# A hybrid decoder layer on eight cores: first loads in pieces, page gathers tied to weight units, cache copies later, activation tables loaded ahead

## The chip, the cores and the metric

The kernel runs on all 8 cores of one Trainium2 chip. The metric is the device time of the slowest core in microseconds (us), lower is better. TensorE is called PE, VectorE DVE, ScalarE ACT, GpSimd POOL and SyncE SP. Each core works for itself: no data goes from core to core.

## The reference, cut to what matters

One layer, for 512 prompt positions and 8 samples of one position each with 2048 cached positions:

```python
h = x @ w_in + b_in      # pool input u, pool gate zp, q, kv of 3 branches, branch gates gn, gate zn, 2 merge gates ga, gb
A = (pool_mix(u) * silu(z_pool)) @ w_up_pool
# NSA: compressed blocks (k and v through a small two-layer map), selected blocks (top 16 of 32, from the cache), window
o = g0 * attend(q, compress(k, v)) + g1 * attend(q, chosen_blocks(k, v)) + g2 * attend(q, window(k, v))
B = (o * silu(z_nsa)) @ w_up_nsa
y = layer_norm(ALPHA * x + (sigmoid(g_A) * A + sigmoid(g_B) * B) @ w_out)
# outputs: y, the new k/v rows of the six kinds, and the window and pool buffers moved on by one row
```

The past keys and values of a sample come from four paged caches through a page table: 16 pages of 128 positions, 128 KB each.

## The kernel before

Core c computes the outputs of 64 prompt rows and of sample c (66 rows with one row of the neighbour), but the keys and values of all 512 prompt positions. So there are two kinds of products. A **kv unit** is a tile of 128 key or value channels against all 514 columns of x: 16 steps of k, in each two banks, in each three matmuls (high weights by high x, high by low, low by high; L487 to L489), 96 matmuls in all. All other **units** (`q`, `u`, `zp`, `zn`, `ga`, `gb`, `a`, `b`, `out`) are 4 steps of k with 512 columns of weights, 12 matmuls (L502 to L504). Every unit is 1 MB of float32 weights, but for gn (192 KB) and the last two fin (512 KB).

`ORDER` lists the 115 units by hand: kv0, kv1, q0 to q4, kv2, q5 to q7, gn, kv3, u0, w1.0, u1, u2, w1.1, u3, kv4, u4 to u7, kv5, zp0 to zp3, kv6, zp4 to zp7, kv7, zn0 to zn2, kv8, w1.2, zn3, zn4, w1.3, zn5, kv9 and so on to kv11; then ga3 to ga15, gb0 to gb15, a0 to a7, b0 to b7, out0 to out11 and fin0 to fin4. The w1 units are the compressing maps; they read the gathered pages `ct` (L542). `late(n)` is the n-th unit after kv11 (late(0) is ga3, late(11) ga14, late(17) gb4, late(28) gb15, late(31) a2), `after(u, n)` the n-th after u. The attention of the prompt and of the sample is cut into stages that PE, ACT and DVE do ahead of given late units (L592 to L706).

SP loads the units in that order (`STREAM`: x in four groups of 1 MB with kv0 behind the first, kv1 behind the last, then `xo`, the 80 columns of its own rows) into a ring of 5 buffers of 1 MB, 9 at the end. It waits, in order, until the unit that held a buffer before has been used by PE (`used`, the semaphore `unit_used`, SP's L318). ACT rounds each unit into its high part (`split_hi`, L772), DVE subtracts (`split_lo`, L926), two or three units ahead, and PE waits on `lo_done`. PE turns each finished chunk of rows (L527), ACT (L797) and DVE (L1240) evacuate it; ACT (L787) and DVE (L938) evacuate a kv unit.

POOL issues everything else through its own DMA queue, in this order: constants; 16 gathers of the compressed key cache (`cmp_pages(0)`), one after the other; the copies of the two window caches (511 KB each, DRAM to DRAM) and of the state; the stores of kv0 to kv3; once w1.1 is used, 16 gathers of the compressed value cache; the stores of kv4 to kv7; the store of u, which DVE waits for in `pool_sums(0)` at unit zn2 (`u_out`, L990); mask, stores of kv8 to kv11; 16 gathers of selected keys `kT` and two window loads; a selection for the ranking (L450); 2 times 8 gathers of selected values `vS`; the constants of the norm (L458, L459). At L542 PE waits for all pages of `ct`, at L671 (late(17), late(21)) for those of `kT`, at L706 (ahead of late(31)) for those of `vS`.

After the last unit DVE computes mean and variance, ACT the root (L911), DVE and ACT and POOL the normed rows, SP stores y.

Of the kernel before, what the change touches and what calls it, by code (L numbers as in the profile page):

```python
# [100 lines left out]
STREAM = [("x", 0), ORDER[0]] + [("x", g) for g in range(1, 4)] + [ORDER[1], ("xo", 0)] + ORDER[2:]  # L101
AT = {u: n for n, u in enumerate(STREAM)}
SPLIT = [u for u in STREAM if u[0] not in RAW_KINDS]
SPLIT_NO = {u: n for n, u in enumerate(SPLIT)}
W_UNITS = [u for u in ORDER if u[0] not in RAW_KINDS]
# [3 lines left out]
def ring(order, slots, extra):  # L109
# [9 lines left out]
    for n, u in enumerate(order):  # L119
        free = [s for s, at in extra.items() if at == n] + free  # L120
        s = min(free, key=given_free)
        count[s] = count.get(s, 0) + 1
        out[u] = (s, last.get(s), count[s])
        last[s] = u
# [31 lines left out]
def build():  # L156
# [24 lines left out]
    with ExitStack() as ctx:  # L181
# [77 lines left out]
        raw_in = [sem(f"raw_in{s}") for s in range(R_LATE)]  # L259
        hi_done, lo_done, unit_used = sem("hi_done"), sem("lo_done"), sem("unit_used")  # L260
# [50 lines left out]
        def slot_in(eng, u):  # L311

            s, _, count = RAW[u]
# [45 lines left out]

        def parts(u):  # L360

            r = raw_of(u)
            if u[0] == "x":
                ks = slice(4 * u[1], 4 * u[1] + 4)
                return r.rearrange("p (k c) -> p k c", k=4), xall[:, 0, ks, :], xall[:, 1, ks, :]
# [6 lines left out]
        def _(sp):  # L372
            for n, u in enumerate(STREAM):
                slot, before, _ = RAW[u]
                if before is not None:
# [11 lines left out]
                elif slot == 8:  # L387
                    sp.wait_ge(so_kept, 1)
                sp.dma_start(raw_of(u), source(u)).then_inc(raw_in[slot], 16)
# [7 lines left out]
        def _(pool):  # L397
# [8 lines left out]
            def gather(n, dst, signal, pages=range(NPG)):  # L406
                for g in pages:
                    pool.indirect_dma_start(dst(g), None, cache_d[n], bass.IndirectOffsetOnAxis(ap=idx[:, g:g + 1], axis=0)  # L408
                                            ).then_inc(signal, 16)

            def cmp_pages(n):
                pool.dma_start(ct[:, GROUPS - 1, :, :].rearrange("p j n -> p (j n)"), pe_d[n]).then_inc(cmp_in, 16)
                gather(n, lambda g: ct[:, 2 * g:2 * g + 2, :, :].rearrange("p h j n -> p (h j n)"), cmp_in)
# [14 lines left out]
            cmp_pages(0)  # L428
# [3 lines left out]
            for t in range(4):  # L432
                store(t)
            used(pool, ("w1", 1))
            cmp_pages(1)
            for t in range(4, 8):
                store(t)
# [971 lines left out]
```

## Time and profile before

| | us |
|---|---|
| runs of the kernel before | 554.52, 562.71, 593.99 (median 562.71) |
| the profiled execution | 553.19 |
| its span on the slowest core (core 3) | 551.6 |
| spans of cores 0 to 7 | 536.8, 548.9, 539.9, 551.6, 541.5, 531.6, 536.6, 544.4 |

The profiled execution took 1.6 us more than its span. Of the span of core 3, PE was busy in 496.4 us (90%), DVE in 333.2 (60%), ACT in 264.5 (48%), POOL in 124.5 (23%). 138.27 MB were moved, at a mean of 251 GB/s. Busy times of PE overlap from one matmul to the next, so a stretch with PE busy throughout can still have slow steps; the spacing of the starts is its real pace.

### The profile page before, as it was taken

What the parts mean: (1) busy time and instruction counts of PE and PEld (TensorE: products, weight loads), DVE (VectorE), ACT (ScalarE), POOL (GpSimd) and SP (SyncE); (2) the same over time, 40 slices, a digit from 0 to 9 for tenths busy, and PEclk for the clock granted to TensorE, in tenths of its full rate; (3) what the DMA queues carried; (4) which work ended last, traced back from release to release, by engine and by line L of the source; (5) the groups of instructions that cost most, each with busy time, mean ns of one, the idle gap of its engine ahead of it and who ended that gap; (6) DMA issues with size and microseconds to landing.
All of it is one profiled execution on the core that took longest, in us unless ns stands there. A gap on an engine that the chain in (4) does not pass through costs nothing.

```text
span 551.6 us, 7930 instructions; the slowest of 8 cores (531.6 to 551.6 us)
## 1 busy us (share of the span) xinstructions
PE 496.4 (90%) x3036; PEld 365.7 (66%) x3036; DVE 333.2 (60%) x345; ACT 264.5 (48%) x221; POOL 124.5 (23%) x110
## 2 busy tenths in 40 slices
PE   0799798999299999999999989999999999899980
PEld 0796678888186977989689745664666456465570
DVE  1575434252445475365635768779789567698983
ACT  2544424150435363332622766586357556575721
POOL 2028810028300001001000786005572010000002
PEclk9999998999699999999999999999999999999995
DMA  7997978596677594875746799995879959999901
GB/s 231 317 293 213 350 197 267 158 300 179 211 231 209 204 321 112 250 279 201 240 157 218 234 317 346 333 349 187 298 228 328 381 188 264 350 330 346 365 6 39
DMA packets 22508, 138.27 MB, mean 251 GB/s; under 512 B 3822, under 2 KB 3966, under 8 KB 7394
## 3 DMA queue, kind: packets, MB, share of 16 engines
q1 hardware_dynamic: 17592, 124.09, 67.4%
q0 software_dynamic: 4880, 13.69, 9.0%
q8 instruction: 24, 0.39, 0.3%
q14 instruction: 12, 0.10, 0.1%
HBM read 136.56 MB, written 2.31 MB: 252 GB/s over the span
## 4 chain that ended last, share of the span: by engine, by line
PE 74%; DMA 13%; another core or an unknown queue 3%; DVE 3%; issue 3%; ACT 2%; DVEq 0%; SPq 0%; ACTq 0%
DMA raw<-units 13%; PE bank L502 12%; PE bank L504 12%; PE bank L503 12%; PE bank L487 8%; PE bank L489 8%; PE bank L488 8%; PE bank L542 2%; DVE raw_r L926 2%; PE bank L645 1%; ACT hi L772 1%; PE bank L671 1%; PE bank L706 1%; PE bank L618 1%
## 5 line engine op out<-in xcount | busy, mean ns | idle before, releaser
L926 DVE TENSOR_TENSOR raw_r<-raw,hi 128x2048 fp32r<-128x2048 f32 (+1 forms) x110 | 247.0, 2254 | 106.7 <-ACT hi L772 102.7
L772 ACT ACTIVATE hi<-raw 128x2048 fp32r<-128x2048 f32 (+1 forms) x110 | 206.8, 1887 | 138.7 <-DMA raw<-units 101.6
L487 PE MATMUL bank<-xall,hi 128*128 128x256 f32 (+1 forms) x384 | 110.7, 288 | 21.1 <-DVE raw_r L926 19.7
L502 PE MATMUL bank<-hi,xo 128*66 128x512 f32 (+2 forms) x272 | 106.4, 393 | 11.4 <-DVE raw_r L926 11.4
L489 PE MATMUL bank<-xall,raw_r 128*128 128x256 f32 (+1 forms) x384 | 110.0, 286 | 0.0
L488 PE MATMUL bank<-xall,hi 128*128 128x256 f32 (+1 forms) x384 | 109.9, 286 | 0.0
L503 PE MATMUL bank<-hi,xo 128*66 128x512 f32 (+2 forms) x272 | 104.8, 387 | 0.0
L504 PE MATMUL bank<-raw_r,xo 128*66 128x512 f32 (+2 forms) x272 | 104.7, 387 | 0.0
L487 PEld LDWEIGHTS bank<-xall,hi 128*128 128x128 f32 x384 | 74.4, 194 | 21.9 <-issue 21.3
L488 PEld LDWEIGHTS bank<-xall,hi 128*128 128x128 f32 x384 | 74.6, 194 | 0.2
L489 PEld LDWEIGHTS bank<-xall,raw_r 128*128 128x128 f32 x384 | 74.1, 193 | 0.0
L502 PEld LDWEIGHTS bank<-hi,xo 128*66 128x66 f32 (+1 forms) x272 | 38.1, 140 | 36.8 <-issue 16.3
L504 PEld LDWEIGHTS bank<-raw_r,xo 128*66 128x66 f32 (+1 forms) x272 | 38.0, 140 | 24.5 <-issue 1.1
L503 PEld LDWEIGHTS bank<-hi,xo 128*66 128x66 f32 (+1 forms) x272 | 38.2, 140 | 21.6 <-issue 0.9
L787 ACT ACTIVATE kvT<-bank,bias_sb 128x256 f32<-128x256 f32 x8 | 3.8, 477 | 60.5 <-PE bank L489 47.1
L424 POOL DMA_DIRECT2D kv<-kvT x8 | 4.4, 545 | 109.9 <-DVE kvT L938 109.9
L408 POOL DMA_INDIRECT kT<-slc_k,idx x16 | 28.0, 1749 | 4.3 <-issue 4.3
L938 DVE TENSOR_SCALAR kvT<-bank,bias_sb 128x258 f32<-128x258 f32 x8 | 3.9, 486 | 40.2 <-PE bank L489 29.4
L408 POOL DMA_INDIRECT vS<-slc_v,idx x16 | 24.6, 1540 | 11.0 <-PE bank L671 7.1
L408 POOL DMA_INDIRECT ct<-cmp_k,idx x16 | 24.1, 1509 | 4.3 <-issue 4.3
L465 POOL TENSOR_TENSOR xnat<-xnat,shift_b 66x512 f32<-66x512 f32 x2 | 3.1, 1553 | 85.0 <-ACT xnat L916 85.0
L408 POOL DMA_INDIRECT ct<-cmp_v,idx x16 | 18.5, 1154 | 4.3 <-issue 4.3
(254 smaller groups left out, 571.7 us busy)
## 6 DMA issues: line engine op xcount, KB each, us to landing
raw<-units SPq DMA_DIRECT2D x112, 1024.0 KB, 16.5
raw<-x_all SPq DMA_DIRECT2D x4, 1028.0 KB
raw<-units SPq DMA_DIRECT2D x2, 512.0 KB, 13.5
raw<-x_own SPq DMA_DIRECT2D x1, 640.0 KB
gain_b<-ln POOLq DMA_DIRECT2D x1, 528.0 KB, 8.7
shift_b<-ln POOLq DMA_DIRECT2D x1, 528.0 KB, 13.6
xnat<-x_nat POOLq DMA_DIRECT2D x1, 528.0 KB, 19.4
y<-xnat SPq DMA_DIRECT2D x4, 130.0 KB
```

What stands on the lines that cost most here:

```text
L408: pool.indirect_dma_start(dst(g), None, cache_d[n], bass.IndirectOffsetOnAxis(ap=idx[:, g:g + 1], axis=0)).then_inc(signal, 16)
L487: pe.matmul(out, wh, xall[:, 0, k, cols], start=(k == 0), stop=False)
L488: pe.matmul(out, wh, xall[:, 1, k, cols], start=False, stop=False)
L489: last = pe.matmul(out, wl, xall[:, 0, k, cols], start=False, stop=(k == KD - 1))
L502: pe.matmul(out, x[:, k, 0, rows], high[:, cs], start=(k == 0), stop=False)
L503: pe.matmul(out, x[:, k, 1, rows], high[:, cs], start=False, stop=False)
L504: last = pe.matmul(out, x[:, k, 0, rows], low[:, cs], start=False, stop=(k == kt - 1))
L542: last = pe.matmul(pb[6][:, 0:GROUPS * QB], w1[:, j * P:(j + 1) * P], ct[:, :, jj, :], start=(jj == 0), stop=(jj == CB - 1))
L618: pe.matmul(pb[b + br][:, :], q, kvT[:, at + h, 0:SEQ], start=True, stop=False)
L645: last = pe.matmul(out, vnat[:, 2 * br + h, r, :], pT[:, br, r * P:(r + 1) * P], start=False, stop=(br == 1 and r == 3))
L772: act.activation(h, r, ACT.Copy).then_inc(hi_done, 1)
L926: dve.tensor_tensor(lo, r, h.bitcast(F32), ALU.subtract).then_inc(lo_done, 1)
```

## The change

- **First loads.** The four groups of x come in two halves each, kv0 and kv1 in four quarters each, with a semaphore for each piece. The order is x0 first half, kv0 first quarter, x0 second half, x1 first half, kv0 second quarter and so on. ACT and DVE split each piece by itself, PE waits in kv0 for the piece of each two steps of k, in kv1 for each four.
- **Products of zeros.** DVE clears a stretch of `kvT` at the start, and PE does 8 matmuls of zeros with 256 columns ahead of the first unit.
- **Gathers apart.** Ahead of each gather POOL waits until a given unit is used: for compressed keys two pages for each of q0 to q4, kv2, q5, q6; for compressed values one page for each of u3 to zp7; for `kT` four pages for each three units from ga3 to ga14; for `vS` one page for each of gb4 to gb11, then two for each of gb12 to gb15.
- **Copies later.** The copies of the window caches and of the state stand behind the store of kv7, ahead of the store of u.
- **Tables ahead.** ACT does a Copy of one column at the start, and a Sqrt of one column ahead of its wait for the variance (DVE clears that column at late(0)).

```diff
...
 STREAM = [("x", 0), ORDER[0]] + [("x", g) for g in range(1, 4)] + [ORDER[1], ("xo", 0)] + ORDER[2:]
+PIECES = {("x", g): 2 for g in range(4)} | {ORDER[0]: 4, ORDER[1]: 4}
+FIRST = [(*("x", 0), 0)] + [p for g in range(4) for p in ((*ORDER[0], g), ("x", g, 1), ("x", g + 1, 0))][:-1] \
+    + [(*ORDER[1], i) for i in range(4)]
 AT = {u: n for n, u in enumerate(STREAM)}
-SPLIT = [u for u in STREAM if u[0] not in RAW_KINDS]
+SPLIT = FIRST + [u for u in STREAM if u[0] not in RAW_KINDS and u not in PIECES]
 SPLIT_NO = {u: n for n, u in enumerate(SPLIT)}
+SPLIT_NO.update({u: SPLIT_NO[(*u, n - 1)] for u, n in PIECES.items()})
 W_UNITS = [u for u in ORDER if u[0] not in RAW_KINDS]
...
         s = min(free, key=given_free)
-        count[s] = count.get(s, 0) + 1
+        count[s] = count.get(s, 0) + (u not in PIECES)
         out[u] = (s, last.get(s), count[s])
...
         raw_in = [sem(f"raw_in{s}") for s in range(R_LATE)]
+        piece_in = {p: sem("in_" + "_".join(map(str, p))) for p in FIRST}
+        warm = sem("warm")
         hi_done, lo_done, unit_used = sem("hi_done"), sem("lo_done"), sem("unit_used")
...
+            if u in piece_in:
+                eng.wait_ge(piece_in[u], 16)
+                return
             s, _, count = RAW[u]
...
+        def piece(whole, u):
+
+            n = PIECES[u[0:2]]
+            size = size_of(u[0:2]) // n
+            return whole[:, u[2] * size:(u[2] + 1) * size]
+
         def parts(u):
+            if u in piece_in:
+                whole = u[0:2]
+                if u[0] != "x":
+                    return piece(raw_of(whole), u), piece(high_of(whole), u), piece(low_of(whole), u)
+                ks = slice(4 * u[1] + 2 * u[2], 4 * u[1] + 2 * u[2] + 2)
+                return piece(raw_of(whole), u).rearrange("p (k c) -> p k c", k=2), xall[:, 0, ks, :], xall[:, 1, ks, :]
             r = raw_of(u)
-            if u[0] == "x":
-                ks = slice(4 * u[1], 4 * u[1] + 4)
-                return r.rearrange("p (k c) -> p k c", k=4), xall[:, 0, ks, :], xall[:, 1, ks, :]
             if u[0] == "xo":
...
         def _(sp):
+            for p in FIRST[:-4]:
+                sp.dma_start(piece(raw_of(p[0:2]), p), piece(source(p[0:2]), p)).then_inc(piece_in[p], 16)
             for n, u in enumerate(STREAM):
                 slot, before, _ = RAW[u]
+                if u in PIECES and u != ORDER[1]:
+                    continue
                 if before is not None:
...
                     sp.wait_ge(so_kept, 1)
+                if u == ORDER[1]:
+                    for p in FIRST[-4:]:
+                        sp.dma_start(piece(raw_of(u), p), piece(source(u), p)).then_inc(piece_in[p], 16)
+                    continue
                 sp.dma_start(raw_of(u), source(u)).then_inc(raw_in[slot], 16)
...
-            def gather(n, dst, signal, pages=range(NPG)):
+            def gather(n, dst, signal, pages=range(NPG), pace=None):
                 for g in pages:
+                    if pace is not None:
+                        used(pool, pace(g))
                     pool.indirect_dma_start(dst(g), None, cache_d[n], bass.IndirectOffsetOnAxis(ap=idx[:, g:g + 1], axis=0)
...
-            def cmp_pages(n):
+            def cmp_pages(n, pace):
                 pool.dma_start(ct[:, GROUPS - 1, :, :].rearrange("p j n -> p (j n)"), pe_d[n]).then_inc(cmp_in, 16)
-                gather(n, lambda g: ct[:, 2 * g:2 * g + 2, :, :].rearrange("p h j n -> p (h j n)"), cmp_in)
+                gather(n, lambda g: ct[:, 2 * g:2 * g + 2, :, :].rearrange("p h j n -> p (h j n)"), cmp_in, pace=pace)
...
             pool.wait_ge(idx_ready, 1)
-            cmp_pages(0)
+            cmp_pages(0, lambda g: ORDER[2 + g // 2])
+            for t in range(4):
+                store(t)
+            used(pool, ("w1", 1))
+            cmp_pages(1, lambda g: after(("w1", 1), 1 + g))
+            for t in range(4, 8):
+                store(t)
             for src, dst in ((win_k_d, wink_o), (win_vn_d, winv_o)):
...
             pool.dma_start(st_o, state_n_d[1:HALO, :]).then_inc(out_done, 16)
-            for t in range(4):
-                store(t)
-            used(pool, ("w1", 1))
-            cmp_pages(1)
-            for t in range(4, 8):
-                store(t)
             chunk_posted(pool, "u", 1)
...
-            gather(2, lambda g: kT[:, g, :, :].rearrange("p h t -> p (h t)"), slck_in)
+            gather(2, lambda g: kT[:, g, :, :].rearrange("p h t -> p (h t)"), slck_in,
+                   pace=lambda g: late(3 * g // 4))
             pool.dma_start(wkT[:, :, :].rearrange("p h t -> p (h t)"), win_kT_d).then_inc(win_in, 16)
...
                 pool.wait_ge(ss_ready, 1 + 2 * half)
-                gather(3, lambda g: vS[:, g, :], slcv_in, range(half * NPG // 2, (half + 1) * NPG // 2))
+                gather(3, lambda g: vS[:, g, :], slcv_in, range(half * NPG // 2, (half + 1) * NPG // 2),
+                       pace=lambda g: late(17 + g if g < 8 else 25 + (g - 8) // 2))
...
                     pe.wait_ge(kv_b, t - 1)
-                pe.wait_ge(lo_done, SPLIT_NO[u] + 1)
+                if t > 1:
+                    pe.wait_ge(lo_done, SPLIT_NO[u] + 1)
                 for k in range(KD):
-                    if t == 0 and k % 4 == 0 and k > 0:
-                        pe.wait_ge(lo_done, SPLIT_NO[("x", k // 4)] + 1)
+                    if t == 0 and k % 2 == 0:
+                        pe.wait_ge(lo_done, max(SPLIT_NO[("x", k // 4, k // 2 % 2)], SPLIT_NO[(*u, k // 4)]) + 1)
+                    if t == 1 and k % 4 == 0:
+                        pe.wait_ge(lo_done, SPLIT_NO[(*u, k // 4)] + 1)
                     wh, wl = high[:, k * P:(k + 1) * P], low[:, k * P:(k + 1) * P]
...
             whole = slice(0, NR)
+            pe.wait_ge(warm, 2)
+            for _ in range(8):
+                pe.matmul(pb[7][:, 0:2 * P], kvT[:, 7, 0:P], kvT[:, 7, P:3 * P], start=True, stop=True)
             rows_of = {"a": (yo, whole), "b": (oo, whole), "out": (mo, whole), "u": (xo, full)}
...
                 slot_in(act, u)
-                if u in W_NO:
+                if u in W_NO and u not in PIECES:
                     slot, before, _ = HI[u]
...
                 side.setdefault(after(("b", 2 * t + 1), TURN + 1), []).append(lambda t=t: merged_hi(t))
+            act.wait_ge(warm, 1)
+            act.activation(stat[:, 62:63], stat[:, 63:64], ACT.Copy)
             for u in split_at(-1):
...
                     keep_chunk(u)
+            act.activation(stat[:, 60:61], stat[:, 61:62], ACT.Sqrt)
             act.wait_ge(var_ready, 1)
...
                 used(dve, ("kv", 11))
+                dve.memset(stat[:, 61:62], 0.0)
                 dve.memset(oT[:, :, 0:1], 0.0)
...
                       ("fin", 3): (("fin", 1), 13, 1), ("fin", 4): (("fin", 2), 14, 1)}
+            dve.memset(stat[:, 63:64], 0.0).then_inc(warm, 1)
+            dve.memset(kvT[:, 7, 0:3 * P], 0.0).then_inc(warm, 1)
             for u in split_at(-1):
...
             for n, u in enumerate(ORDER):
```

## Rows read from the trace of the kernel before

**Rows 1.** Spans and granted clock of the cores (us, share of full speed).

```profile
core 3: 551.6 us, clock 0.969
...
core 7: 544.4 us, clock 0.976
```

**Rows 2.** Shares of the chain that ended last, from the page.

```profile
PE 74%; DMA 13%; another core or an unknown queue 3%; DVE 3%; issue 3%; ACT 2%; DVEq 0%; SPq 0%; ACTq 0%
```

**Rows 3.** Core 3 to 32 us: timeline, then two steps of the chain.

```profile
17.83 0.55 PE L487 MATMUL bank<-xall,hi 128*128 128x256 f32 x1 [17.83 <-DVE raw_r L926]
...
24.33 1.93 ACT L772 ACTIVATE xall<-raw 128x2056 fp32r<-128x2056 f32 x1 [1.42 <-DMA raw<-x_all]
...
26.35 2.30 DVE L926 TENSOR_TENSOR xall<-raw,xall 128x2056 fp32r<-128x2056 f32 x1 [1.04 <-ACT xall L772]
...
22.45 0.21 PE bank L489
...
27.10 0.12 PE bank L487
```

**Rows 4.** Core 3, 120 to 127 us: packets, MB, share of 16 engines.

```profile
q1 hardware_dynamic: 235, 1.67, 72.3%
q0 software_dynamic: 97, 0.27, 18.9%
```

**Rows 5.** The chain of core 3 behind kv2 (start, us, what).

```profile
73.86 8.47 DMA raw<-units
...
87.33 0.36 PE bank L487
```

**Rows 6.** Queue of POOL, core 3, 68 to 72 us.

```profile
q0 software_dynamic: 154, 1.22, 93.7%
```

**Rows 7.** Timeline of ACT, reading kv3 and kv5: core 3, then core 7.

```profile
100.68 0.48 ACT L787 ACTIVATE kvT<-bank,bias_sb 128x256 f32<-128x256 f32 x1 [5.86 <-PE bank L489]
167.95 0.48 ACT L787 ACTIVATE kvT<-bank,bias_sb 128x256 f32<-128x256 f32 x1 [9.02 <-PE bank L489]
...
100.74 0.48 ACT L787 ACTIVATE kvT<-bank,bias_sb 128x256 f32<-128x256 f32 x1 [6.27 <-PE bank L489]
156.16 0.48 ACT L787 ACTIVATE kvT<-bank,bias_sb 128x256 f32<-128x256 f32 x1 [5.09 <-PE bank L489]
```

**Rows 8.** Timelines of PE and DVE on core 3, 130 to 146 us.

```profile
132.60 0.28 PE L489 MATMUL bank<-xall,raw_r 128*128 128x258 f32 x1
...
137.91 0.49 DVE L938 TENSOR_SCALAR kvT<-bank,bias_sb 128x258 f32<-128x258 f32 x1 [10.78 <-remote]
145.96 0.49 DVE L1240 TENSOR_TENSOR uT<-bank,bias_sb 128x320 f32<-128x320 f32 x1 [7.56 <-remote]
```

**Rows 9.** Core 7: busy PE, PEld, DVE, ACT, POOL; clock; DMA share; GB/s.

```profile
310.00:320.00 10.00, 5.42 (x27) 3.14 (x26) 5.83 (x8) 7.49 (x10) 8.47 (x6) 1.00 1.01 317
```

**Rows 10.** Core 3: DVE behind the store of u, zn3, w1.2 (chain).

```profile
226.04 0.28 DVE L990 TENSOR_SCALAR uT<-uT,cst 128x120 f32<-128x120 f32 x1 [5.18 <-DMA u<-uT]
...
228.74 1.92 ACT L772 ACTIVATE hi<-raw 128x2048 fp32r<-128x2048 f32 x1 [10.29 <-DMA raw<-units]
...
233.46 4.45 PE bank L542 x32
```

**Rows 11.** Core 3: last `vS` gather, POOL's queue 420 to 424, chain.

```profile
414.84 2.81 POOL L408 DMA_INDIRECT vS<-slc_v,idx  x1 [0.27 <-issue]
...
q0 software_dynamic: 64, 0.15, 12.1%
...
428.06 0.53 PE bank L698 x2
...
437.32 7.00 PE bank L706 x32
```

**Rows 12.** The end of core 3: ACT, then DVE.

```profile
537.03 1.28 ACT L911 ACT_TABLE_LOAD   x1 [9.54 <-DVE hid L1283]
...
538.63 0.16 DVE L1291 RECIPROCAL hid<-hid 66x1 f32<-66x1 f32 x1 [1.02 <-ACT hid L911]
```

## The prediction

> **What bounds the kernel now.** I read the spans of all cores first. The time is that of the slowest, and the cores differ: core 3 takes 551.6 us, core 7, the slowest of the other half, 544.4 [rows 1]. So a gain counts only down to the next core. On core 3 the chain that ended last is PE for 74%, DMA for 13% and "another core or an unknown queue" for 3% [rows 2]. PE's own work hardly changes, so all that the edit can give lies in the other 26%: the start, the waits for loads, the unknown waits, the end. I then read the timelines of core 3 at these places, and used the times at which ACT reads the kv units as marks of where PE stands, against core 7.
>
> **The start.** The first matmul starts at 17.83 [rows 3], as it needs all of x0 and kv0. But kv0 does not end sooner for an earlier start alone: its last quarter needs x3, which lands at 24.33, is rounded in 1.93 and subtracted in 2.30 until 28.65 [rows 3]. From there 24 matmuls are left at 0.12 each, 2.9 us: kv0 ends at 31.5. With pieces the bytes ahead of the last one are the same 5.1 MB, so it lands at about 24.3 too. Behind it are half a rounding (1.0), half a subtraction (1.2) and 12 matmuls (1.4): 27.9, and with 0.3 for the fixed part of more instructions 28.2. The gain is 3.3 us. The products of zeros and the first table load count for little: the first matmuls do run at 0.21 apiece (the 1.2 GHz level) and not at 0.12 (2.4 GHz) [rows 3], but that is PE time which it has while x3 is under way. Bounds: 1 (12 slow matmuls at the end, 1.1, and slower pieces) to 5.
>
> A part of this can turn around, as the pieces have shorter rows (4 KB and 2 KB for 8 KB). The 235 packets of SP's queue moved 1.67 MB with 72.3% of 16 engines in 7 us, 48 engine-us per MB; the 97 smaller packets of POOL's queue moved 0.27 MB with 18.9%, 78 per MB [rows 4]. If the pieces went like those, 5.1 MB would take 5.1 x 30 / 16 = 9.5 us more. They are nearer in size to the large ones, so I take nothing, and keep it as a rival.
>
> The Trainium skill, in "DMA: Bandwidth & Descriptors", section "Bandwidth", speaks against the pieces too: it wants at least 1 MiB in each DMA. With the fixed 2 us of its section "Anatomy of one DMA", seven more DMAs done one by one would cost an estimated 14 us. Here several are queued at once, and no row prices that.
>
> **From q0 to kv3.** kv3 can be loaded only into the buffer that kv2 frees. Its load takes 8.47 us from 73.86, and PE goes on at 87.33, 13.5 later [rows 5]; q5 to q7 are 36 matmuls of 0.23, 8.3, and gn about 1, so some 4 of it are a wait. Ahead of it POOL's queue takes 93.7% of the engines for 4 us with 1.22 MB, most of it the two cache copies [rows 6]. The change takes these copies (1.0 MB) away from here and puts six page gathers (0.8 MB) behind kv2, q5 and q6. Fewer pages are also under way up to q4. I take 2 us, bounds 0 and 4.
>
> **The compressed values.** On core 7 it is 55.42 us from the reading of kv3 to that of kv5, on core 3 67.27 [rows 7]: 11.85 more for the same work. The trace shows where: kv4's last matmul starts at 132.60, but DVE, which waits for PE's signal of it, goes on only at 137.91, and is held a second time until 145.96 [rows 8]; ACT and SP go on at the same moments, and PE has run dry meanwhile. The releaser is called remote, though no core writes to another. It happens while POOL issues its 16 gathers back to back. Cores 1 and 2 wait there too, core 0 shorter, cores 4 to 7 not at all, though they issue the same gathers: the burst may be a condition, but is not the whole cause. With one gather behind each unit there is no burst, and I take the 11.85 on core 3 as gone. Then core 3 stands at 539.8 before all else and core 7 at 544.4: core 7 sets the time, and only 7.2 of the 11.85 count.
>
> **The late units.** From 310 to 320 core 7 has PE idle for 4.6 us with the DMA engines at 1.01, and POOL issues six gathers [rows 9]. Behind units of some 3.7 us, four pages for three, it would be 3.6: 2.4 pages fewer, 0.31 MB, 1.0 us at that row's 317 GB/s. Take 1, bounds -1 (the bytes come back at a worse moment) and 4.6.
>
> **What the change adds.** (1) The store of u now stands behind 1.0 MB of copies. DVE waits for it in `pool_sums(0)`, and behind that wait stand its subtraction of zn3 and all later ones, for which PE waits. Now DVE goes on at 226.04, having waited 5.18, and zn3 is rounded from 228.74 [rows 10]. Three more issues of half a us, and 1.0 MB at the pace of rows 6, 3.3 us, bring DVE to 231 and zn3's landing to 232; it is ready 4.2 later, at 236.3. PE needs it after the 32 matmuls of w1.2, at 237.9 [rows 10]. So it is hidden by 1.6 us of PE's work; with that cover gone it costs up to 3. (2) The last two pages of `vS` wait for gb15, which is used at 428.06. Now the last gather is issued by 417.65, and its queue has 0.15 MB left in 420 to 424: up to 6.35 to land. Two issues take 2.4 at the shortest and 6.2 when each takes 2.81 as that one, so they land by 436.9 to 440.6; PE asks at 437.32 [rows 11]. Nothing to 3.3. (3) The other gathers end six or more units ahead of their reader, which hides them; of POOL's entries behind them only the window loads have a reader near, with six units of cover. For (1) to (3) together I take 1, as each row is nearer to the hidden end; bounds 0 and 6.
>
> **The end.** ACT loads the root's table at 537.03 in 1.28, and DVE idles 1.02 for it ahead of its reciprocal [rows 12]; the rest lies beside other work of DVE. So 1.0 goes. The Trainium skill, "ScalarE: Activation LUTs", section "What ACT_TABLE_LOAD costs", counts 1.38 us of draining on top of each load; with it the reciprocal could not start at 538.63, so the trace has the smaller price.
>
> **Sum.** Core 7: 544.4 - 3.3 - 2 - 1 + 1 - 1.0 = 538.1. Core 3: 551.6 - 11.85 - 6.3 = 533.5. The profiled execution took its span plus 1.6: 539.7, so **540 us**. Against its own 553.19 that is 2.4% less, against the median of 562.71 4.0%; another run (554.52) stands by the profiled one.
>
> **Rivals.**
> - *The late signals stay*, because their cause is not the burst, for which speaks that only half of the cores show them. Core 3 stays the slowest: 551.6 - 6.3 + 1.6 = 547. Chance 0.15.
> - *The added waits show*: zn3 at 3 and the last pages at 3.3, for 1 in the sum: 545. Chance 0.14.
> - *The small pieces cost bandwidth*: 9.5 later for 3.3 earlier, 540 + 12.8 = 553. Rows 4 speak for some of it. Chance 0.06.
> - *More is gained*: the start at 5, kv3 at 4, the idle time of rows 9 gone: 540 - 7.3 = 533. Chance 0.06.
> - *Slower*: each paced gather starts when a unit is used, and so does the load which that unit's buffer allows. If the gather goes ahead of a load for which PE waits, it costs 0.131 MB / 317 GB/s = 0.41 us, all 64 of them 26: 566. It turns the gain of 13 us into a loss from 32 gathers on. Against it: cores 4 to 7 took gathers back to back beside u3 to u7 without any wait. Chance 0.04.
> - The forecast itself: 0.55.
>
> **Chances.** A measurement of this kernel can tell about 2% from no change. Against the profiled execution that bound is 542, against the median 551.5. The forecast (mostly) and the larger gain are faster by either, 547 and 545 by the second alone, 553 by none; weighing both bounds alike gives 0.75 for faster, 0.21 for the same and 0.04 for slower. The range of 8 in 10 takes in 533, 545 and 547 and the bounds of the small terms: 531 to 550.
>
> **What will show it.** Right: the first matmul near 10 and kv0 done by 28.5; from kv3 to kv5 55 to 56 us on all cores and no remote wait; core 3 no longer above core 7; kv3 read near 95; no table load between variance and root. Wrong: x3 landing after 26 (small pieces); remote waits of ACT and DVE; DVE's wait in `pool_sums(0)` so long that PE idles ahead of zn3; PE idle ahead of the 32 matmuls that read `vS`.

## The result: no gain, and 18 us above the forecast

The changed kernel takes 557.95 us (median of 42 runs), the kernel before 556.41 in the same jobs. Medians are of all runs, but ratios leave out those in which one half of the cores shows a lower granted clock, as these take a few per cent longer. The ratio is 1.0046, 95% interval 1.0029 to 1.0063: within 2%, and if anything slower. The forecast was 540, range 531 to 550, with 0.75 for faster. Its profiled execution took 559.84.

The spans of some cores after the change (to be read beside [rows 1]):

```profile
core 1: 558.2 us, clock 0.955
...
core 3: 555.7 us, clock 0.963
core 4: 540.9 us, clock 0.971
...
core 7: 555.1 us, clock 0.964
```

Core 7, from which the forecast of 538.1 was summed, went from 544.4 to 555.1, and core 1 is now the slowest. The shares of the chain that ended last, after (before: [rows 2]):

```profile
PE 71%; DMA 17%; issue 3%; DVE 2%; ACT 2%; POOL 2%; SPq 1%; DVEq 1%; ACTq 0%; POOLq 0%
```

"Another core or an unknown queue" is gone, as forecast. DMA has grown from 13% to 17%, and POOL, absent before, has 2%. To see where, I cut each core's timeline at fixed marks: ACT's reading of the banks of kv1, kv3, kv5, kv7, kv9, kv11, then of the turned chunks a1 and a3 (the rows `nat<-bank`), then the end. The mean over the eight cores of each stretch, in us:

| stretch | before | after | difference |
|---|---|---|---|
| start to kv1 | 43.4 | 44.6 | +1.2 |
| kv1 to kv3 | 56.7 | 50.4 | -6.3 |
| kv3 to kv5 | 59.3 | 55.3 | -4.0 (core 3: -11.9) |
| kv5 to kv7 | 45.6 | 45.8 | +0.2 |
| kv7 to kv9 | 49.0 | 55.5 | +6.5 |
| kv9 to kv11 | 42.3 | 42.3 | 0 |
| kv11 to a1 | 131.5 | 130.6 | -0.9 |
| a1 to a3 | 12.9 | 25.8 | +12.9 |
| a3 to the end | 100.6 | 99.3 | -1.3 |
| sum (mean span) | 541.4 | 549.5 | +8.1 |

(Rounding leaves the last column 0.2 off its sum.)

The first stretches give about 9 us, and two later ones take 19 back.

**kv3 to kv5.** ACT on core 1 reads kv3 and kv5 (answers to [rows 7] and [rows 8]): 55.42 us, where core 3 had 67.27 before. No core waits for "remote" any more:

```profile
97.26 0.48 ACT L823 ACTIVATE kvT<-bank,bias_sb 128x256 f32<-128x256 f32 x1 [1.86 <-PE bank L522]
...
152.68 0.48 ACT L823 ACTIVATE kvT<-bank,bias_sb 128x256 f32<-128x256 f32 x1 [5.75 <-PE bank L522]
```

**kv7 to kv9.** POOL, DVE and ACT on core 1 (answer to [rows 10]; the number in brackets is the idle time before the row, and what ended it):

```profile
200.49 0.54 POOL L464 DMA_DIRECT2D wink<-win_k_rows  x1
...
202.00 0.95 POOL L467 DMA_DIRECT2D u<-uT  x1
...
221.40 0.28 DVE L1029 TENSOR_SCALAR uT<-uT,cst 128x120 f32<-128x120 f32 x1 [15.64 <-DMA u<-uT]
...
221.62 1.91 ACT L808 ACTIVATE hi<-raw 128x2048 fp32r<-128x2048 f32 x1 [18.45 <-DMA raw<-units]
```

Before, on core 3, DVE waited 5.18 us there and ACT 10.29. The store of u, issued right behind the copies, lands 19 us after its issue, and so late does zn3. Three windows of that core (columns: length, then busy us of PE, PEld, DVE, ACT and POOL, granted clock, DMA share, GB/s) show more:

```profile
202.00:214.00 12.00, 12.00 (x84) 10.15 (x83) 3.77 (x3) 1.17 (x1) 0.95 (x2) 1.00 0.98 170
214.00:222.00 8.00, 8.00 (x64) 8.00 (x63) 0.53 (x2) 0.38 (x1) 0.00 (x0) 1.00 0.94 176
222.00:226.00 4.00, 0.63 (x5) 0.38 (x3) 3.26 (x7) 2.51 (x2) 0.00 (x0) 1.00 1.05 311
```

The DMA engines are busy for 0.94 to 0.98 of the time, but move 170 to 176 GB/s, half of what they move from 222 on. PE lives on what is there until 222, then is busy for 0.63 us of 4.

The copies are not the whole of this. On this core the two cache copies have landed by 211.8 and the state's by 218.8, and the rate stays low until the store of u lands at 221.3. A kernel below, which makes the copies at its end ("copies last"), has the same low rate while the store of u is under way with no copies beside it; its core 1:

```profile
200.10:213.50 13.40, 13.40 (x89) 10.81 (x87) 4.61 (x3) 2.58 (x2) 0.92 (x2) 1.00 0.95 153
213.50:217.50 4.00, 4.00 (x36) 4.00 (x35) 1.49 (x7) 1.62 (x1) 0.00 (x0) 1.00 0.95 309
```

So a slow stretch beside the store of u is there with and without the copies. What the copies ahead of it do is make it longer: from the issue of that store to its landing it is 17.3 us on the mean of eight cores after the change, for 9.2 before, 9.8 with the copies early again and 12.1 with the copies last. Why the loads are slow beside the store of u isn't known.

**a1 to a3.** The gathers of `vS` on POOL, core 1 (answer to [rows 11]; the second column is how long the issue took):

```profile
412.78 8.16 POOL L436 DMA_INDIRECT vS<-slc_v,idx  x1 [1.05 <-PE bank L537]
421.21 4.52 POOL L436 DMA_INDIRECT vS<-slc_v,idx  x1 [0.27 <-issue]
426.00 1.92 POOL L436 DMA_INDIRECT vS<-slc_v,idx  x1 [0.27 <-issue]
428.19 0.95 POOL L436 DMA_INDIRECT vS<-slc_v,idx  x1 [0.27 <-issue]
...
435.10 0.95 POOL L436 DMA_INDIRECT vS<-slc_v,idx  x1 [0.27 <-issue]
```

and the chain behind the last one:

```profile
435.10 6.24 DMA vS<-slc_v,idx
441.47 9.32 PE bank L739 x32
```

Before, the last issue stood at 414.84 and PE began these 32 matmuls at 437.32 without a wait [rows 11]. Now the last pages land at 441, and PE waits 10.1 us for them on core 1 (10.1 to 11.3 on the eight cores). The rows of DVE at the same time say what held POOL:

```profile
413.10 4.47 DVE L965 TENSOR_TENSOR raw_r<-raw,hi 128x2048 fp32r<-128x2048 f32 x2
417.50 0.41 DVE L1280 TENSOR_TENSOR gb<-bank,bias_sb 128x264 f32<-128x264 f32 x1
417.84 2.27 DVE L965 TENSOR_TENSOR raw_r<-raw,hi 128x2048 fp32r<-128x2048 f32 x1
...
420.43 6.67 DVE L965 TENSOR_TENSOR raw_r<-raw,hi 128x2048 fp32r<-128x2048 f32 x3
```

(x2 and x3 are subtractions in a row.) The third subtraction ends at 420.11, the issue of 8.16 us at 420.94, 0.83 later. The second of the x3 ends near 424.9, the issue of 4.52 at 425.73: again 0.83. The third of them ends at 427.10, the issue of 1.92 at 427.92. So a gather's issue that meets DVE's subtraction of two SBUF tiles waits for its end, also through several in a row, and then takes its usual time. Over all cores of this trace 270 gather issues took 1.2 us or more, and 262 of them ended 0.78 to 0.90 us behind the end of such a subtraction. Those with DVE busy for under a twentieth of them took 0.95 (74 issues, 0.96 at most). POOL's direct DMA issues are not held: 94 of them stood inside a subtraction, and the longest took 0.95. The gather reads its indices (`idx`) from SBUF, the direct one doesn't; that this makes the difference fits, but no run isolates it.

The Trainium skill has this in "SBUF — State Buffer", section "SBUF: two separate sides": a DVE operation with two SBUF inputs takes the port pair that it shares with GpSimd for its whole length, against a GpSimd operation that reads SBUF, and the other one blocks. The trace agrees, with the 262 of 270. The figure that the section "A bandwidth-pool intuition that's wrong" of that page has for a DMA beside another DVE operation (a tensor_copy), DVE's end plus about 0.115 us, differs from the 0.82 here; the measurement decides, and 0.82 is close to the whole 0.95 of a free issue.

**The end.** ACT loads the root's table ahead of the wait (answer to [rows 12]), and DVE's reciprocal now comes 0.73 behind its variance (at 545.18 and 544.45 on core 1) where it came 1.83 behind (538.63 and 536.80 on core 3 before). 1.1 us are saved:

```profile
535.39 1.28 ACT L948 ACT_TABLE_LOAD   x1
...
544.70 0.20 ACT L950 ACTIVATE hid<-hid 66x1 f32<-66x1 f32 x1 [7.81 <-DVE hid L1325]
```

### The profile page after: what moved, and what is told of

Read it like the earlier page. It is cut to its first block, busy times and chain, and to the rows that moved or that the text cites. A ratio compares the mean times of both kernels' runs of the same rounds, so it can differ in the third digit from the quotient of the medians.

```text
span 558.2 us, 8090 instructions; the slowest of 8 cores (540.9 to 558.2 us)
## 1 busy us (share of the span) xinstructions
PE 507.1 (91%) x3052; PEld 373.6 (67%) x3052; DVE 334.9 (60%) x358; ACT 266.1 (48%) x233; POOL 137.6 (25%) x110
## 4 chain that ended last, share of the span: by engine, by line
PE 71%; DMA 17%; issue 3%; DVE 2%; ACT 2%; POOL 2%; SPq 1%; DVEq 1%; ACTq 0%; POOLq 0%
DMA raw<-units 13%; PE bank L535 11%; PE bank L537 11%; PE bank L536 11%; PE bank L520 8%; PE bank L522 8%; PE bank L521 8%; DMA raw<-x_all 3%; PE bank L575 3%; PE bank L739 2%; POOL vS L436 2%; PE bank L678 1%; PE bank L704 1%; SPq L392 1%; DMA vS<-slc_v,idx 1%
## 5 line engine op out<-in xcount | busy, mean ns | idle before, releaser
L965 DVE TENSOR_TENSOR raw_r<-raw,hi 128x2048 fp32r<-128x2048 f32 (+2 forms) x116 | 247.9, 2146 | 105.5 <-ACT hi L808 101.6
L808 ACT ACTIVATE hi<-raw 128x2048 fp32r<-128x2048 f32 (+2 forms) x116 | 207.7, 1798 | 152.7 <-DMA raw<-units 98.5
L520 PE MATMUL bank<-xall,hi 128*128 128x256 f32 (+1 forms) x384 | 112.2, 292 | 10.3 <-DVE raw_r L965 6.3
L522 PE MATMUL bank<-xall,raw_r 128*128 128x256 f32 (+1 forms) x384 | 111.2, 290 | 0.0
L521 PE MATMUL bank<-xall,hi 128*128 128x256 f32 (+1 forms) x384 | 111.0, 289 | 0.0
L520 PEld LDWEIGHTS bank<-xall,hi 128*128 128x128 f32 x384 | 75.6, 197 | 12.3 <-issue 11.7
L521 PEld LDWEIGHTS bank<-xall,hi 128*128 128x128 f32 x384 | 75.8, 197 | 0.3
L522 PEld LDWEIGHTS bank<-xall,raw_r 128*128 128x128 f32 x384 | 75.3, 196 | 0.0
L436 POOL DMA_INDIRECT vS<-slc_v,idx x16 | 33.3, 2082 | 26.6 <-PE bank L537 24.5
L436 POOL DMA_INDIRECT ct<-cmp_v,idx x16 | 25.3, 1583 | 46.7 <-PE bank L522 28.4
L436 POOL DMA_INDIRECT kT<-slc_k,idx x16 | 24.5, 1529 | 29.5 <-PE bank L537 27.8
```

The lines of the kernel that those rows point to most:

```text
L520: pe.matmul(out, wh, xall[:, 0, k, cols], start=(k == 0), stop=False)
L521: pe.matmul(out, wh, xall[:, 1, k, cols], start=False, stop=False)
L522: last = pe.matmul(out, wl, xall[:, 0, k, cols], start=False, stop=(k == KD - 1))
L808: act.activation(h, r, ACT.Copy).then_inc(hi_done, 1)
L965: dve.tensor_tensor(lo, r, h.bitcast(F32), ALU.subtract).then_inc(lo_done, 1)
```

## The experiments

Sixteen kernels on four chips; each ratio is to the kernel before on the same chip. Where a number of a stretch stands, it is the mean of eight cores as in the table above.

### One part of the change taken back at a time

**Values free.** The `vS` gathers are issued back to back again, all else as in the change:

```diff
-                gather(3, lambda g: vS[:, g, :], slcv_in, range(half * NPG // 2, (half + 1) * NPG // 2),
-                       pace=lambda g: late(17 + g if g < 8 else 25 + (g - 8) // 2))
+                gather(3, lambda g: vS[:, g, :], slcv_in, range(half * NPG // 2, (half + 1) * NPG // 2))
```

> The changed kernel with the gathers of the selected values issued back to back again, as before the change; all else stays changed. Theory V (the last pages come late, since POOL gets no turn beside DVE's back-to-back subtractions): PE no longer waits ahead of the 32 matmuls that read vS (10.1 us on core 1 in the changed kernel), a3 is read 13 us behind a1 on every core, not 26, and the time falls by 8 to 13 us, to some 546. Rival W (the pages are paid for by the DMA engines wherever they are issued): the wait goes, but the loads of a2 to b7 come late by as much, and the time stays within 2 us.

Measured: 546.13 us, ratio 0.9816 (0.9755 to 0.9878). a1 to a3 is 12.9 again on every core, and PE no longer waits for pages: theory V. The pacing of these 16 gathers alone costs 2.3%, 12.8 us.

**Copies early.** The two cache copies and the state's copy stand behind the first page gathers again:

```diff
             cmp_pages(0, lambda g: ORDER[2 + g // 2])
+            for src, dst in ((win_k_d, wink_o), (win_vn_d, winv_o)):
+                pool.dma_start(dst, src[1:512, :]).then_inc(out_done, 16)
+            pool.dma_start(st_o, state_n_d[1:HALO, :]).then_inc(out_done, 16)
             for t in range(4):
                 store(t)
```

> The changed kernel with the cache copies back behind the gathers of the compressed keys; all else stays changed. Theory C (the copies hold up u's store, which DVE waits for, and the load of zn3): kv7 to kv9 takes 49 us again and not 54 to 57, DVE waits some 5 us for u's store and not 15.6, and the time falls by 5 to 7 us if nothing else binds. Rival: the copies cost the same at either place, so kv3 is read 4 to 6 us later and the time stays.

Measured: 553.63 us, ratio 0.9971 (0.9937 to 1.0006), 0.75% below the change. kv7 to kv9 is 48.8 for 55.5, and DVE waits 2.2 to 6.7 us for the store of u: theory C. But kv1 to kv3 is 53.3 for 50.4, so the total falls by 4.2 us and not by 5 to 7: a part of the rival holds too. Core 2, kv7 and kv9:

```profile
201.49 0.32 ACT L818 ACTIVATE cown<-bank,bias_sb 128x64 f32<-128x64 f32 x1 [6.10 <-PE bank L522]
...
250.23 0.48 ACT L823 ACTIVATE kvT<-bank,bias_sb 128x256 f32<-128x256 f32 x1 [9.00 <-PE bank L522]
```

**Whole loads.** x, kv0 and kv1 are loaded in one DMA per unit, as before (`PIECES`, `FIRST` and `piece` gone); the products of zeros stay.

> The changed kernel with x, kv0 and kv1 in whole loads, each with one semaphore, as before; products of zeros, gathers and copies stay changed. Theory P (pieces move slower in the first microseconds, 1.0 MB in 2 to 10 us where whole loads move 1.8): kv1 is read near 43 on all cores and not at 41 to 46, x3 lands at 24.3 and not at 29, and the time falls by 0 to 3 us. Rival, the prediction's own: pieces gain 3.3 us, so without them the time grows by 3.

Measured: 557.38 us, ratio 1.0024 (0.9998 to 1.0050); the interval overlaps that of the change. kv1 is read at 42.9 for 44.6, as theory P has it. The prediction's own 3 us are ruled out.

**All three back.** What is left of the change is the pacing of the compressed keys and values and of `kT`, the products of zeros, and the table loads.

> All three put back at once (values unpaced, copies early, whole loads); left of the change are the pacing of the compressed pages and of kT, the products of zeros and the tables ahead. By the three theories together, 558 - 12 - 6 - 1.5 = 538 to 540, 3% under the kernel before, with no remote waits between kv3 and kv5 on any core. If the losses are not additive, since another core or the DMA engines then bind, 545 to 550.

Measured: **539.9 us, ratio 0.970 (0.9634 to 0.9766)**, the lowest of the study, though six later kernels lie within this interval. The three single steps (-2.3, -0.75 and -0.2%) add up to 0.972, so within the interval nothing says that they depend on each other.

### The late signals

**Compressed values apart**, alone, on the kernel before:

```diff
-            cmp_pages(1)
+            cmp_pages(1, lambda g: after(("w1", 1), 1 + g))
```

> The kernel before with one thing changed: the 16 gathers of the compressed values go one behind each unit. Theory (the burst makes the late signals of cores 0 to 3 between kv3 and kv5, 3 to 12 us, and nothing else stands in for them): no remote wait there, kv3 to kv5 55.4 us on all cores, the slowest core that of the other half (544.4 in the trace of before): ratio to before 0.985, 545 to 549 us. Rival (it is the fewer pages before kv4 or the later copies that end the late signals): some core of 0 to 3 still above 58 us from kv3 to kv5, ratio 0.995 to 1.0.

Measured: 548.14 us, ratio 0.9856 (0.9814 to 0.9897). Core 3 reads kv3 and kv5 55.37 us apart, with no remote wait, as do all others:

```profile
102.32 0.47 ACT L789 ACTIVATE kvT<-bank,bias_sb 128x256 f32<-128x256 f32 x1 [5.85 <-PE bank L491]
...
157.69 0.48 ACT L789 ACTIVATE kvT<-bank,bias_sb 128x256 f32<-128x256 f32 x1 [7.10 <-PE bank L491]
```

One `pace` gives half of what the fastest kernel gains. The ratio and the 55.4 us are those of the theory; only the slowest core is core 1 (545.8), 0.9 above core 7, and not core 7 itself.

### Place or pacing of the values

**Values sooner.** The pacing stays, the place moves ahead:

```diff
-                       pace=lambda g: late(17 + g if g < 8 else 25 + (g - 8) // 2))
+                       pace=lambda g: late(17 + g // 2 if g < 8 else 20 + (g - 8) // 2))
```

> The change with the 16 pages of vS still apart but two to a unit, the first eight from unit 17 and the last eight from unit 20, so that all are issued ahead of the stretch in which DVE subtracts without a gap. Theory (a gather is held while DVE subtracts from two SBUF tiles, and goes on 0.82 us behind the last subtraction): the last gather is issued near 410 instead of 435, a1 to a3 takes 13 us instead of 26, ratio to before 0.980. Rival (gathers between units are slow to land wherever they stand, as they share the queues with the loads): a1 to a3 stays over 18 us and the ratio over 0.99.

Measured: 547.92 us, ratio 0.9852 (0.9810 to 0.9894), somewhat above the forecast of 0.980; kv7 to kv9 is 57.1 here. The last gather is issued at 401.7 to 413.0, a1 to a3 is 12.9. One issue is still held for 8.9 us on every core, on core 1 the last:

```profile
411.25 8.94 POOL L436 DMA_INDIRECT vS<-slc_v,idx  x1 [0.27 <-issue]
```

but only this one page is held so long, and it is there before PE asks.

**Values late, together.** On the kernel with all three back, the place of the change with no pacing inside the second half: `pace=lambda g: late(25 if g >= 8 else 17)`.

> The kernel with all three back (540 us), but the last eight pages of vS wait together for unit 25, as the first two of them do in the change, and then go back to back with no pacing between them. Theory (it is the place: DVE subtracts without a gap there and holds each gather): the first gather behind that wait takes 7 to 9 us to issue, the next 4 to 5, the last is issued over 20 us behind the first; a1 to a3 takes 25 us and the total is 552. Rival (it is the pacing by units, place and DVE count for nothing): eight issues in 10 to 16 us as in the kernel before, a1 to a3 16 us at most, the total 543.

Measured: 558.97 us, ratio 1.0011 (0.9966 to 1.0055), 19 us above the same kernel with the values free. a1 to a3 is 26.9. Core 0:

```profile
410.73 8.29 POOL L411 DMA_INDIRECT vS<-slc_v,idx  x1 [22.45 <-PE bank L509]
419.32 6.68 POOL L411 DMA_INDIRECT vS<-slc_v,idx  x1 [0.30 <-issue]
426.31 0.95 POOL L411 DMA_INDIRECT vS<-slc_v,idx  x1 [0.30 <-issue]
...
434.36 0.95 POOL L411 DMA_INDIRECT vS<-slc_v,idx  x1 [0.30 <-issue]
```

PE waits 11.0 to 12.6 us for the pages. With the two runs the place is shown to be the cause and the pacing not: pacing at another place costs nothing that shows, the place without pacing costs all of it, and more than the forecast of this run. The mean span grew by 20.5 where a1 to a3 grew by 14.0; the rest (start to kv1 +0.5, kv1 to kv5 +2.3, kv7 to kv9 +1.4, kv11 to a1 +1.3, a3 to the end +1.1, on two different chips) isn't explained.

**Three back, values sooner.** The kernel with all three back, with the pacing of "values sooner".

> The kernel with the values free, the copies early and whole loads, but its vS pages two to a unit as in the run of the change so altered. Theory (the late signals near 380 us, 5.8 us on cores 1 and 3 in the kernel with the values free, come from the burst of eight gathers): they go, and the slowest core, which was one of these, gives 3 us: 537. Rival (they come whenever gathers and loads meet, burst or not, or another core is as late for its start): 540, ratio the same as with the values free (0.970).

Measured: 541.54 us, ratio 0.9743 (0.9698 to 0.9787). The remote waits are gone (two cores had them with the values free, 5.8 and 6.6 us), so the burst is their condition, as the theory has it. But the time is no shorter, and here the rival holds.

### The pieces

**Values free, copies early**, pieces kept.

> The change with the values free and the copies early, its pieces kept: against the kernel that has whole loads too it prices the pieces. Theory (the pieces spread the start: some cores end kv0 at 36 to 42 us instead of 34 to 35, and the slowest one counts): 2 to 4 us slower than with whole loads, 542 to 544. Rival (what is late at kv0 is made up by kv3, as the loads behind are not late): 540, no difference. The forecast of this study would have it 3 us faster: 537.

Measured: 542.71 us, ratio 0.9733 (0.9693 to 0.9774), some 1.8 us above whole loads, within the intervals.

**kv0 and kv1 in pieces, x whole**, else the same (`FIRST` and the slices of x follow; not shown):

```diff
-PIECES = {("x", g): 2 for g in range(4)} | {ORDER[0]: 4, ORDER[1]: 4}
+PIECES = {("x", g): 1 for g in range(4)} | {ORDER[0]: 4, ORDER[1]: 4}
```

> Values free, copies early; kv0 and kv1 in quarters (2 KB rows) as in the change, x in whole quarters of four k tiles (8 KB rows). Against the run with all in pieces it tells which rows slow the start. Theory A (the 2 KB rows cost): the first 8 us move about 1 MB as in the change, the last part of x is rounded near 29 us and ACT reads kv1 near 45. Theory B (it is the number of loads in flight at once, 8 here for 12): x3 near 26 to 27, kv1 near 44. Total 541 to 543 either way.

Measured: 545.08 us, ratio 0.9789 (0.9710 to 0.9867).

**x in pieces, kv0 and kv1 whole** (2 for x, 1 for the units).

> Values free, copies early; x in eight halves (4 KB rows), kv0 and kv1 whole (8 KB rows). Theory A (2 KB rows cost): the first 8 us move 1.8 MB as in the kernel before, the last half of x near 25, kv1 read near 43.5. Theory B (loads in flight at once): last half near 27, kv1 near 44 to 45. Total 540 to 543.

Measured: 543.12 us, ratio 0.9742 (0.9672 to 0.9812).

**Four in flight.**

```diff
-            for p in FIRST[:-4]:
+            for n, p in enumerate(FIRST[:-4]):
+                if n > 3:
+                    sp.wait_ge(piece_in[FIRST[n - 4]], 16)
                 sp.dma_start(piece(raw_of(p[0:2]), p), piece(source(p[0:2]), p)).then_inc(piece_in[p], 16)
```

> Values free, copies early, all pieces as in the change, but SP issues a piece only when the one four ahead of it has landed. Theory B (all pieces are under way at once and the ones behind take bandwidth from those that PE needs next): pieces land in order, the fourth and fifth half of x before 19 us instead of 21.7, PE not idle from 18 to 24 us, kv1 read near 43. Theory A (small rows are slow as such) or the gaps between landing and the next issue cost more: kv1 at 45 or later, total 542 or more.

Measured: 543.75 and 540.78 us in the two runs that can be compared, too few for an interval (the kernel before: 552.79 to 560.89 on this chip).

Between no two of the kernels with an interval do the totals differ by more than their intervals, so I read the first 8 us of loading (2 to 10 us) and the reading of kv1:

| kernel | MB in 2 to 10 us, mean (lowest to highest core) | kv1 read, mean (first to last core) |
|---|---|---|
| before | 2.07 (1.87 to 2.28) | 43.4 (42.8 to 44.4) |
| all three back (whole) | 2.10 (1.90 to 2.26) | 43.2 (42.6 to 43.9) |
| kv0, kv1 in pieces | 1.81 (1.46 to 2.20) | 44.7 (43.7 to 45.9) |
| x in pieces | 1.74 (1.29 to 1.96) | 46.6 (43.8 to 49.5) |
| the change (both) | 1.49 (0.79 to 2.17) | 44.6 (41.2 to 46.2) |
| four in flight | 1.47 (0.76 to 2.12) | 44.4 (41.4 to 47.7) |

Two cores of the change, then core 3 before, 2 to 10 us (columns as above):

```profile
2.00:10.00 8.00, 4.99 (x17) 3.86 (x18) 1.83 (x2) 2.84 (x5) 3.52 (x7) 1.00 0.99 270
...
2.00:10.00 8.00, 5.06 (x16) 3.84 (x16) 1.14 (x1) 1.83 (x3) 3.52 (x7) 1.00 0.88 99
```

```profile
2.00:10.00 8.00, 0.00 (x0) 0.00 (x0) 0.00 (x0) 1.75 (x2) 3.51 (x7) 1.00 0.86 250
```

Core 4 gets 270 GB/s and reads kv1 at 41.2, 2.5 earlier than before: there the forecast of the start nearly comes true. Core 5 gets 99 GB/s with its engines busy for 0.88 of the time, and reads kv1 at 46.0. Short rows of either kind lose bytes (0.26 MB and 0.33, both together 0.58), fewer loads in flight give none back, and cores share what there is unevenly. So theory A holds for the bytes and B falls, but A missed that x whole still lands in time beside the short rows (its last quarter is rounded from 23.5 to 24.9) and that 4 KB rows cost as much as 2 KB ones.

The unevenness has a pattern. In these 8 us of the change, cores 0 to 7 move 1.77, 1.18, 1.79, 1.27, 2.16, 0.79, 2.17 and 0.81 MB. Taken in pairs (0 and 1, 2 and 3, and so on) that is 2.95, 3.06, 2.95 and 2.98 MB; before it was 4.04, 4.24, 4.24 and 4.05. So with short rows a pair moves about 3.0 MB for 4.1, and what one of its cores lacks the other one has. "Four in flight" shows the same (2.87 to 3.12 MB a pair, 0.76 to 2.12 a core). With x alone in pieces the pairs themselves differ (2.99 to 3.87). Which of the two gets more, and why, isn't known.

### Where the copies and the other gathers stand

**Copies last.** Values free, whole loads, the three copies behind `used(pool, ("out", 11))`.

> Values free, whole loads, and the two cache copies and the state's copy moved behind the last unit of out, when all weights have been loaded. Theory (the copies cost where they meet loads: some 2 us up to kv5 when they stand early, 6 to 8 us from kv7 to kv9 when they stand later): kv1 to kv5 106 us, kv7 to kv9 49 us, the end as before: 2 us less than with the copies early, ratio to before 0.966 (0.963 to 0.970). Rival (1.0 MB is hidden where it stood first, or the end waits for it): 0.970 or more.

Measured: 541.72 us, ratio 0.9720 (0.9700 to 0.9741). kv1 to kv5 is 106.1 as expected (107.8 with the copies early), but kv7 to kv9, kv11 to a1 and a3 to the end take 0.6, 1.6 and 1.2 more than there, and nothing is left: the rival.

**Copies last, pieces.**

> The same with x, kv0 and kv1 in pieces as in the change: prices the pieces within one job. Theory (the pieces spread the end of kv0 over the cores, 35 to 42 us for 34 to 35, and give part of it back by kv3): 1 to 3 us slower than with whole loads, ratio 0.968 to 0.972. Rival (made up by kv3): within 0.5 us of it. Forecast of this study: 3 us faster, 0.961.

Measured: 542.64 us, ratio 0.9737 (0.9719 to 0.9756): 0.9 us slower than with whole loads, which is less than the intervals tell. The 3 us faster of the forecast are ruled out.

**Compressed keys together** (`cmp_pages(0, None)` on copies last).

> As with the copies last and whole loads, but the first 16 gathers (the compressed keys) issued back to back as in the kernel before. Theory (2.1 MB of pages ahead of kv2 and kv3 hold these loads up: in the kernel before kv1 to kv5 took 112 us on the undisturbed cores, with these gathers apart 107): kv1 to kv5 110 us, 3 to 5 us slower, ratio 0.972 to 0.975. Rival (the pages cost the same bytes wherever they stand ahead of kv5, and it was the copies): under 1 us slower, 0.967.

Measured: 543.65 us, ratio 0.9744 (0.9719 to 0.9768). kv1 to kv5 is 108.9 for 106.1, the total 1.3 us longer: between theory and rival, within the intervals.

**kT together** (no `pace` for `kT` on copies last).

> As with the copies last and whole loads, but the 16 gathers of kT back to back as in the kernel before. Theory (the forecast's term for the late units: 1 us, bounds -1 and 4.6): 1 us slower, ratio 0.968; no late signal. Rival (a burst beside the loads makes late signals here too): remote waits near 290 to 320 us on some cores and up to 7 us on the slowest.

Measured: 542.94 to 545.62 us in the three runs that can be compared, ratio 0.9770 (0.9736 to 0.9804), some 2.8 us slower, though the intervals touch. kv11 to a1 is 134.9 for 133.0. No late signal at `kT`. That is within the bounds of the forecast's term (1 us, up to 4.6), but no more than that: in the kernels with `kT` paced this stretch takes 130.4 to 133.0, so a term of 1 us can't be read from it.

## Why the prediction was wrong

It failed in four terms of the sum, of which one decides. The order is that of the prediction.

- **Which core counts: right in form.** The late core fell back to the others, and the two large losses fell on all cores alike. But core 7 did not set the time: the slowest is core 1 with 558.2, 3.1 above it.
- **The start (-3.3): wrong.** kv1 is read 1.2 later on average. The step "the bytes ahead of the last one are the same 5.1 MB, so it lands at about 24.3 too" failed: rounding of the last half of x begins at 25.4 to 30.4 over the cores, 28.5 on average, 4.4 later than that of the last quarter before. A second thing went against it: PE started early but ran dry, on core 3 for 4.2 us ahead of 24.3, and the granted clock of 24 to 28 us is 0.50 there, for 1.00 before. The prices of [rows 4] (78 engine-us per MB against 48) were at hand, and I took nothing of them; as a rival they were too high (9.5 us), in the sum nothing was too low. The 2 us that the Trainium skill has in "DMA: Bandwidth & Descriptors", section "Anatomy of one DMA", are for DMAs that GpSimd issues, and these loads are SP's. Nothing near the 14 us worked out from them shows here, as going back to whole loads changes the total by 0.2%. The products of zeros count for next to nothing: in the seven traces with them and whole loads kv1 is read from 0.5 earlier to 0.4 later than before.
- **q0 to kv3 (-2, bounds 0 to 4): right in sign, too small.** -6.3, outside the bounds. In the kernels with the copies there it is -1.5 to -4.3; moving them away gives 3.3 (copies last against all three back) and spacing the compressed keys 2.5 (against compressed keys together). This and the start miss by 4.3 and 4.5 us in opposite ways and cancel, which is luck.
- **The compressed values (-11.85 on core 3): right**, by the trace of the change and by the run that did this alone. What the remote releaser is stays open. It came beside bursts of gathers: between kv3 and kv5 only before, the one kernel with the 16 compressed values back to back; from 370 to 395 us in all 13 kernels that issue eight `vS` gathers back to back, on two or three cores, and in none of the 5 that space them. In each trace these cores are of one half, 0 to 3 or 4 to 7: the same half for all kernels of one chip. There it costs nothing that the totals show.
- **The late units (-1): not refuted.** -0.9 in the trace, 1.9 in the run that undoes it, in a stretch that differs by 2.6 us between kernels that leave it alone.
- **Added wait (1), the store of u behind the copies (0 to 3, "hidden by 1.6 us"): mis-sized.** +6.5. I moved the 1.0 MB at the pace of [rows 6] (3.3 us) and let the loads go on at their own. In fact the store of u lands 8.1 us later behind its issue than before, and until then the loads go at about half their rate. [rows 6] show the copies' share alone; what the loads lose beside them, and beside the store of u that they draw out, was left out.
- **Added wait (2), the last pages of `vS` (0 to 3.3): the term that decides.** +12.9. The failed step is "each takes 2.81 as that one", as the upper bound of an issue. The gather of [rows 11] was itself a held one: it took from 414.84 to 417.65, and DVE's subtraction beside it was

```profile
414.53 2.29 DVE L926 TENSOR_TENSOR raw_r<-raw,hi 128x2048 fp32r<-128x2048 f32 x1 [2.01 <-ACT hi L772]
```

  which ends at 416.82, 0.83 ahead. 2.81 wasn't the price of a gather but the distance to DVE's next gap. In the trace of before 199 of 211 issues of 1.2 us or more ended so. Had I asked what ended the long ones, the next question would have been what DVE does from 417 on, where the change puts the last eight: it subtracts almost without a gap, from 419.01 to 433.03 on core 3. I also counted two late pages, not the whole queue of them: the first held one delays all eight.
- **Added waits (3), hidden: right.** No wait for them shows. (The compressed keys have less cover than "six or more units": w1.0 is the fifth unit behind q6, with kv3 between.)
- **The end (-1.0): right**, 1.1.

Of the rivals, none had this. "The added waits show" named both places and gave 545; the places were right, the sizes a half and a quarter of the measured ones. With the measured terms put in for (1) and (2) the forecast becomes 540 - 1 + 6.5 + 12.9 = 558.4. That it meets the measured 557.95 so closely rests on the two early misses that cancel.

## What to carry to other kernels

A duration in a trace can be a distance: before a long instance bounds a cost, look at what ended it, and at what stands at the place to which the work is moved. A gather issued by GpSimd belongs where DVE has gaps; behind a run of two-input subtractions it costs the run, and its whole queue pays. Spreading a burst of gathers can pay, but measure each move alone: here one `pace` out of four gave half of the gain and another took all of it.

## What I had not expected of the hardware

- An indirect gather's issue is held through up to three subtractions of DVE in a row (8.2 to 8.9 us for 0.95), while direct DMA issues by the same engine are not (0.95 at most, 94 cases).
- While the store of u (260 KB) is under way, the DMA engines are busy for 0.94 to 0.98 of the time and move half of what they move right behind it: 153 GB/s for 309 with no copies beside it, 170 and 176 for 311 behind 1.0 MB of copies. The copies draw this stretch out from 9.2 to 17.3 us.
- In the first 8 us the eight cores share evenly with rows of 8 KB (1.87 to 2.28 MB) and unevenly with 2 and 4 KB (0.79 to 2.17 MB), but neighbouring cores taken in pairs have nearly equal sums (4.04 to 4.24 MB, and 2.95 to 3.06).
